# Routing and shared expert in one stage: weights fetched whole, the choice of experts one phase ahead of its sending, and gate/up, h and the residual by halves

**Profiler page.** How to read it: one execution, slowest core, us unless ns; L and a number is a source line. 1 busy time by engine, 2 the same in 40 slices (tenths; PEclk the granted TensorE clock), 3 DMA queues, 4 the chain that set the end, 5 groups by cost and what they waited for, 6 DMA issues and landing times. The chain is left out here.

```text
span 3412.9 us, 53673 instructions
## 1 busy us (share of the span) xinstructions
PE 2959.8 (87%) x14990; PEld 2455.7 (72%) x14991; DVE 1694.4 (50%) x3021; ACT 1400.0 (41%) x2168; POOL 1012.9 (30%) x1244
## 2 busy tenths in 40 slices
PE   7899979996995799637769999999999999999980
PEld 6777768985874577435547888888888778888870
DVE  3222257755761245545625555555556555555536
ACT  2122246653431345321005455555555555555532
POOL 1000000000220011316742444444444445444434
PEclk9999989966997899868889999999999999999995
DMA  3234254434654122333247878888888888888846
GB/s 127 79 117 160 108 222 151 147 116 162 197 160 139 59 68 81 124 108 100 74 153 257 234 227 252 238 243 258 241 266 257 251 254 235 248 234 247 230 105 215
DMA packets 197848, 609.67 MB, mean 179 GB/s; under 512 B 35001, under 2 KB 67258, under 8 KB 168050
## 3 DMA queue, kind: packets, MB, share of 16 engines
q1 hardware_dynamic: 134482, 382.02, 32.1%
q0 software_dynamic: 55312, 186.49, 22.8%
q10 hardware_dynamic: 7952, 39.85, 3.0%
HBM read 437.88 MB, written 170.39 MB: 178 GB/s over the span
## 5 line engine op out<-in xcount | busy, mean ns | idle before, releaser
L101 PE MATMUL exp_gu<-exp_gu_hi,exp_xt_hi 128*128 x1280 | 515.3, 403 | 7.0 <-DVE exp_gu_lo L2186 5.4
L103 PE MATMUL exp_gu<-exp_gu_hi,exp_xt_lo 128*128 x1280 | 502.5, 393 | 0.0
L102 PE MATMUL exp_gu<-exp_gu_lo,exp_xt_hi 128*128 x1280 | 500.3, 391 | 0.0
L2186 DVE TENSOR_TENSOR exp_gu_lo<-exp_raw_gu,exp_gu_hi (+1 forms) x128 | 293.7, 2295 | 166.8 <-ACT exp_gu_hi L2124 166.8
L2252 POOL TENSOR_TENSOR exp_gate_tile<-exp_gate_tile 128x1 f32<-128x1 f32 x160 | 91.2, 570 | 770.1 <-DMA acc<-exp_out,exp_put_rows 545.9
L101 PEld LDWEIGHTS exp_gu<-exp_gu_hi,exp_xt_hi 128*128 128x128 f32 x1280 | 243.1, 190 | 52.5 <-issue 7.6
L2253 POOL DMA_INDIRECT acc<-exp_out,exp_put_rows x160 | 270.3, 1690 | 32.0 <-issue 26.0
L103 PEld LDWEIGHTS exp_gu<-exp_gu_hi,exp_xt_lo 128*128 128x128 f32 x1280 | 241.3, 188 | 52.5
L101 PE MATMUL exp_y<-exp_dn_hi,exp_ht_hi 128*128 x640 | 264.7, 414 | 15.7 <-ACT exp_out L2148 12.3
L102 PEld LDWEIGHTS exp_gu<-exp_gu_lo,exp_xt_hi 128*128 128x128 f32 x1280 | 242.0, 189 | 45.4
L2196 DVE TENSOR_TENSOR exp_xt_lo<-exp_tp,exp_xt_hi 128x1024 fp32r<-128x1024 f32 x161 | 197.2, 1225 | 117.0 <-ACT exp_xt_hi L2135 116.6
(11 more groups left out here) (325 smaller groups left out, 6361.8 us busy)
## 6 DMA issues: line engine op xcount, KB each, us to landing
exp_raw_gu<-in_exp_gate SPq DMA_DIRECT2D x64, 1024.0 KB, 5.2
exp_raw_gu<-in_exp_up SPq DMA_DIRECT2D x64, 1024.0 KB, 7.7
exp_raw_dn<-in_exp_down SPq DMA_DIRECT2D x64, 1024.0 KB, 11.0
qt<-proj_out ACTq DMA_DIRECT2D x12, 1024.0 KB, 6.0
kt<-proj_out ACTq DMA_DIRECT2D x12, 1024.0 KB, 6.0
attn_q_t<-qt SPq DMA_DIRECT2D x12, 1024.0 KB, 6.4
attn_k_t<-kt SPq DMA_DIRECT2D x12, 1024.0 KB, 8.7
attn_v_t<-v SPq DMA_DIRECT2D x12, 1024.0 KB, 11.0
```

The lines of the kernel that those rows point to most:

```text
L101: pe.matmul(out, a_hi, b_hi, start=first, stop=False)
L102: pe.matmul(out, a_hi, b_lo, start=False, stop=False)
L103: return pe.matmul(out, a_lo, b_hi, start=False, stop=last)
L2186: dve.tensor_tensor(by_chunk(gu_lo, s, part), raw_chunk(s, part), f32(by_chunk(gu_hi, s, part)), ALU.subtract).then_inc(gu_cut, 1)
```

**Starting point.**

| what | value |
|---|---|
| median of three runs | 3407.87 us (3402.72 to 3418.66) |
| profiled execution | 3414.47 us, span 3412.9 us |
| TensorE, busy share of the span | 87% |
| VectorE, ScalarE, GpSimd | 50%, 41%, 30% |
| first row transpose of the stage | 1437.68 us |
| first gate/up product of the shared expert | 1559.93 us |
| last residual of the shared expert | 1771.38 us |
| TensorE busy, 1475 to 1500 us | 5.90 of 25 us |
| TensorE busy, 1550 to 1575 us | 23.64 of 25 us |
| GpSimd waits for the last step of the placement | 20.1 us, once |

**Computes.**

```python
scores = sigmoid(hf @ w_router)                       # (2048, 64)
biased = scores + router_bias
group_score = top_k(biased by group of 8, 2).sum      # best 4 of 8 groups stay
idx = top_k(where(expert_mask, biased, -1e30), 8)
gates = scores[idx] / scores[idx].sum * 2.5
# the pairs (token, expert) are sorted by expert, padded to blocks of 128, and run expert by expert
routed = sum over the chosen experts of gate * ((silu(x @ exp_gate[e]) * (x @ exp_up[e])) @ exp_down[e])
shared = (silu(hf @ sh_gate) * (hf @ sh_up)) @ sh_down
x = layer_norm(alpha * x + routed + shared)
```

**Modification.** The ring of three weight buffers goes. `sh_down` comes in one transfer and `sh_gate` and `sh_up` in two, issued by ScalarE while it works on the second and third row tiles; they land in tiles of their own or in the space that later holds the residual rows and the outputs. They are cut in six pieces (four of gate/up, two of down), ScalarE's part after row tiles 6 to 11, and residual rows are fetched after the last piece is cut. Row tiles for the router have three buffers instead of two.

`pick(1)` stands ahead of the first phase; within phase i VectorE runs `send(i+1)`, the gating of the first half of h, `pick(i+2)`, and the gating of the second half. `ranks` of groups 2 and 3 run in the down products of the phase before, into another PSUM bank. `up` takes the gate and up chunk of one half of h, then those of the other, and signals each. `down` fills one half of the 1024 columns after the other, and the residual is added by halves. The scratch of `send` lies in the weights' raw tile and not in the output buffers.

```diff
-        sp_w = Splitter(st, D, 3)
+        XA = 3
...
-        sp_w.add(sh_gate, gu_hi[:, :, 0:HID], gu_lo[:, :, 0:HID])
-        gu_cut = sp_w.add(sh_up, gu_hi[:, :, HID:], gu_lo[:, :, HID:])
-        dn_cut = sp_w.add(sh_down, dn_hi, dn_lo)
+        dn_raw = st.sb("dn_raw", [P, HC, D])
+        rows_io = st.sb("rows_io", [P, 4, D])
+        gu_raw = rows_io[:, :, :].rearrange("p u d -> p (u d)").rearrange("p (k n) -> p k n", k=KC)
+        gu_parts, dn_parts = 4, 2
...
-        xa = st.sb("xa", [P, 2, D])
-        xr = st.sb("xr", [P, 2, D])
-        out = st.sb("out", [P, 2, D])
+        xa = st.sb("xa", [P, XA, D])
+        xr, out = rows_io[:, 0:2, :], rows_io[:, 2:4, :]
...
-        picked = out[:, :, :].rearrange("p u d -> p (u d)").rearrange("p (t k e) -> p t k e", k=TOPK, e=E)
+        picked = dn_raw[:, :, :].rearrange("p c d -> p (c d)").rearrange("p (t k e) -> p t k e", k=TOPK, e=E)
...
-        rank = tb
+        def rank(g):
+            return tb(g) if g < 2 else ps[:, 5, 0:J * E]
+
...
-                sp_w.cut_lo(pool)
+                for n in range(gu_parts + dn_parts):
+                    raw, hi, lo = weights(n)
+                    pool.wait_ge(w_hi_cut, n + 1)
+                    pool.tensor_tensor(lo, raw, f32(hi), ALU.subtract).then_inc(w_cut, 1)
...
-                    if n >= 6:
-                        sp_w.load(sp, 2 * (n - 6), 2 * (n - 6) + 2)
-                load_a(NT)
-                load_a(NT + 1)
+                for n in range(NT, NT + XA):
+                    load_a(n)
+                sp.wait_ge(w_cut, gu_parts + dn_parts)
...
-                    for c in range(2 * HC):
-                        for k in range(KC):
-                            last = product(pe, gu[:, c, :], gu_hi[:, k, c * P:(c + 1) * P], gu_lo[:, k, c * P:(c + 1) * P],
-                                           xg_hi[:, s, k, :], xg_lo[:, s, k, :], k == 0, k == KC - 1)
-                        if c == 2 and between < NG:
-                            ranks(between)
-                    last.then_inc(gu_ready, 1)
+                    for half in range(HC):
+                        for c in (half, HC + half):
+                            if c == 3 and 1 <= i < NG - 1:
+
+                                pe.wait_ge(slot_ready, i + 2)
+                            for k in range(KC):
+                                last = product(pe, gu[:, c, :], gu_hi[:, k, c * P:(c + 1) * P],
+                                               gu_lo[:, k, c * P:(c + 1) * P], xg_hi[:, s, k, :], xg_lo[:, s, k, :],
+                                               k == 0, k == KC - 1)
+                        last.then_inc(gu_ready, 1)
+                        if i == 0 and half == 0:
+                            ranks(1)
...
-                        pe.wait_ge(h_ready, i + 1)
-                        pe.wait_ge(slot_ready, min(i + 2, NG))
-                    if n:
-
-                        pe.wait_ge(out_ready, n)
-                    for c in range(HC):
-                        for m in range(2):
+                        pe.wait_ge(h_ready, 2 * (i + 1))
+                        if i == 0:
+                            pe.wait_ge(slot_ready, 2)
+                    for m in range(2):
+                        if n:
+
+                            pe.wait_ge(out_ready, 2 * n + m - 1)
+                        for c in range(HC):
...
+                        if j == 1 and i + 2 < NG:
+                            ranks(i + 2)
...
+                def split(n):
+                    if n < dn_parts:
+                        act.wait_ge(dn_loaded, 16)
+                    else:
+                        act.wait_ge(gu_loaded, 32)
+                    raw, hi, lo = weights(n)
+                    act.activation(hi, raw, ACT.Copy).then_inc(w_hi_cut, 1)
...
-                    if n >= 7:
-                        sp_w.cut_hi(act, 2 * (n - 7), 2 * (n - 7) + 2)
+                    if n == 2:
+                        for m, dram in enumerate((sh_gate, sh_up)):
+                            act.dma_start(gu_raw[:, :, m * HID:(m + 1) * HID], dram.rearrange("(k p) n -> p k n", p=P))\
+                                .then_inc(gu_loaded, 16)
+                    if n == 1:
+                        act.dma_start(dn_raw[:, :, :], sh_down.rearrange("(c p) n -> p c n", p=P)).then_inc(dn_loaded, 16)
+                    if 6 <= n < 6 + gu_parts + dn_parts:
+                        split(n - 6)
...
-                def silu(i):
-                    dve.wait_ge(sg_ready, i + 1)
-                    s.then(dve.tensor_tensor(sg[:, :, :], sg[:, :, :], gu[:, 0:HC, :], ALU.mult))
-                    dve.tensor_tensor(sg[:, :, :], sg[:, :, :], gu[:, HC:2 * HC, :], ALU.mult).then_inc(h_product, 1)
-                    dve.wait_ge(hh_ready, i + 1)
-                    dve.tensor_tensor(h_lo[:, :, :], sg[:, :, :], f32(h_hi[:, :, :]), ALU.subtract).then_inc(h_ready, 1)
+                def silu(i, half):
+                    n = 2 * i + half
+                    dve.wait_ge(sg_ready, n + 1)
+                    s.then(dve.tensor_tensor(sg[:, half, :], sg[:, half, :], gu[:, half, :], ALU.mult))
+                    dve.tensor_tensor(sg[:, half, :], sg[:, half, :], gu[:, HC + half, :], ALU.mult).then_inc(h_product, 1)
+                    dve.wait_ge(hh_ready, n + 1)
+                    dve.tensor_tensor(h_lo[:, half, :], sg[:, half, :], f32(h_hi[:, half, :]), ALU.subtract)\
+                        .then_inc(h_ready, 1)
...
-                    dve.scalar_tensor_tensor(out=out[:, n % 2, :], in0=xr[:, n % 2, :], scalar=ALPHA, in1=acc[:, :],
-                                             op0=ALU.mult, op1=ALU.add).then_inc(out_ready, 1)
+                    for m in range(2):
+                        cols = slice(m * 512, (m + 1) * 512)
+                        dve.wait_ge(acc_ready, 2 * n + m + 1)
+                        dve.scalar_tensor_tensor(out=out[:, n % 2, cols], in0=xr[:, n % 2, cols], scalar=ALPHA,
+                                                 in1=acc[:, cols], op0=ALU.mult, op1=ALU.add).then_inc(out_ready, 1)
...
+                pick(1)
                 for i in range(NG):
                     if i + 1 < NG:
-                        pick(i + 1)
                         send(i + 1)
-                    silu(i)
+                    silu(i, 0)
+                    if i + 2 < NG:
+                        pick(i + 2)
+                    silu(i, 1)
```

More of the change, by code:

```diff
@@ L1489, in stage_route_and_shared, with weights @@
         ps = st.ps("ps", [P, 8, 512])
-        (a_loaded0, a_loaded1, r_loaded0, r_loaded1, ta_ready, ta_hi, ta_lo, gu_ready, sg_ready, hh_ready, h_ready,
+        a_loaded = [st.sem(f"a_loaded{u}") for u in range(XA)]
+        gu_loaded, dn_loaded, w_hi_cut, w_cut = (st.sem(n) for n in ("gu_loaded", "dn_loaded", "w_hi_cut", "w_cut"))
+        (r_loaded0, r_loaded1, ta_ready, ta_hi, ta_lo, gu_ready, sg_ready, hh_ready, h_ready,
          acc_ready, out_ready, stored0, stored1, link) = (st.sem(n) for n in (
-             "a_loaded0", "a_loaded1", "r_loaded0", "r_loaded1", "ta_ready", "ta_hi", "ta_lo", "gu_ready",
+             "r_loaded0", "r_loaded1", "ta_ready", "ta_hi", "ta_lo", "gu_ready",
              "sg_ready", "hh_ready", "h_ready", "acc_ready", "out_ready", "stored0", "stored1", "link"))
-        a_loaded, r_loaded, stored = [a_loaded0, a_loaded1], [r_loaded0, r_loaded1], [stored0, stored1]
+        r_loaded, stored = [r_loaded0, r_loaded1], [stored0, stored1]
+        def weights(n):
+            if n < dn_parts:
+                return dn_raw[:, n, :], dn_hi[:, n, :], dn_lo[:, n, :]
+            k = slice((n - dn_parts) * KC // gu_parts, (n - dn_parts + 1) * KC // gu_parts)
+            return gu_raw[:, k, :], gu_hi[:, k, :], gu_lo[:, k, :]
         (consts, bias_loaded, chosen_ready, rank_ready, slot_ready, count_ready, nblk_ready, incl_ready, past_ready,
@@ L1565, in load_a @@
                 def load_a(n):
-                    if n >= 2:
-                        sp.wait_ge(ta_ready, n - 1)
+                    if n >= XA:
+                        sp.wait_ge(ta_ready, n - XA + 1)
                     t = fetched[n]
-                    sp.dma_start(xa[:, n % 2, :], x_dram[t * P:(t + 1) * P, :]).then_inc(a_loaded[n % 2], 16)
+                    sp.dma_start(xa[:, n % XA, :], x_dram[t * P:(t + 1) * P, :]).then_inc(a_loaded[n % XA], 16)
                 def load_r(n):
                     if n >= 2:
-                        sp.wait_ge(out_ready, n - 1)
+                        sp.wait_ge(out_ready, 2 * (n - 1))
                     t = shared_tiles[n]
@@ L1580, in store @@
                     t = shared_tiles[n]
-                    sp.wait_ge(out_ready, n + 1)
+                    sp.wait_ge(out_ready, 2 * (n + 1))
                     sp.dma_start(acc_dram[t * P:(t + 1) * P, :], out[:, n % 2, :]).then_inc(stored[n % 2], 16)
@@ L1607, in _ @@
                 for n in range(NT):
-                    if NT + 2 + n < len(fetched):
```

(68 more changed lines are left out.)

**Predicted.** The prediction took row transfers queued behind weights to bound the first half, then VectorE, and TensorE's waits for h the second. Gains of 25 and about 19 us made 3408 less 44, 3364 us, between 3343 and 3384.

**Effect.** Faster: a run takes 1.2% less time than it did.

| | before | after |
|---|---|---|
| median of four runs each | 3409.95 us (3402.72 to 3418.66) | 3369.34 us (3364.83 to 3374.30) |
| ratio | | 0.9876, 95% interval 0.9859 to 0.9894 |
| profiled execution, span | 3414.47, 3412.9 us | 3364.83, 3362.9 us |
| start of the first row transpose | 1437.68 us | 1434.14 us |
| from there to the first gate/up product | 122.25 us | 98.21 us |

The median fell by 40.6 us (3409.95 less 3369.34); beside the 3407.80 us that the kernel before took in seven later runs it is 38.5 us. In the pair of profiled executions the first part of the stage is 24.0 us shorter and the four phases of the shared expert are 22.5 us shorter; everything behind is equal to 0.1 us. The 3.5 us that lie ahead of the first transpose belong to code that was not changed.

A forecast was written before the change was run, and what follows sets the result against it.

The forecast's parts named there:

- First part, forecast 25 us earlier: Router's fetch of sixteen row tiles: taking weights out of the row queue and a third row buffer end it 25 us earlier.
- this half bound by transfers: Router's row fetch: TensorE waits 80.6 us for row tiles, because row loads queue behind weight loads awaiting a three-buffer ring.
- The terms of VectorE's pace: First part after the change: VectorE sets the pace with choice 10.3 us, sending 12.9, eight cuts with transposes about 18.
- The third row buffer: Router's row fetch: rows get a third buffer, counted within the 25 us gain, with no size of its own.
- About 3 us for early rows beside 3 MB of weights: First part: early row loads run slower beside 3 MB of weights, costing some 3 us.
- Waits for h: 6 us worse in the first phase, then 4.5, 9 and 2 better: Four phases: TensorE's 41.0 us wait for h changes by these amounts, as first-chunk gate work hides under the second.
- The residual by halves, about 10 us less what the stores take: Down products: 8.9 us of waits and the last eight tiles' lengthened rhythm return about 10 us, part lost to two-deep stores.
- 19 were forecast: Second half, the phases: h waits and residual by halves together gain about 19 us.
- The other side: Strongest way to no gain: bunched weights delay rows and cuts, early h waits lengthen 10 us; time about 3412 us.
- GpSimd's scatters: GpSimd's scatters start earlier too and should stay ahead of TensorE's end; no size given.
- The sum, 44 us: Whole kernel: 3408 less 44 is 3364 us; everything behind the stage only moves.

**Why the forecast held, and which of its terms were off.**

The main cause is the way in which the shared expert's weights were fetched. In the kernel before they came in 18 pieces through three buffers on the queue that also fetched the rows. Each row tile stood behind a piece that waited for a buffer, and ScalarE cut the pieces that held the buffers only after the row tile before, so the last eight tiles came 8 to 9 us apart, once 15. With the fetch changed and the whole of the phases left as it was, the kernel took 3383.4 us beside 3407.8 us in the same runs, 24.4 us of the 38.5 to 40.6 that the full change gained. What in the new fetch does it, the queue of its own, the whole transfers or the earlier cuts, was not separated; the third row buffer was, and does nothing. The rest came from the order of VectorE's work in the phases and from the halves of h and of the residual: with each of these taken away by itself the phases took 10.6, 6.5 and 6.1 us more in the traces, and the kernel 7.6, 2.4 and 3.8 us more by the medians, which by themselves would settle none of the three.

- **First part, forecast 25 us earlier.** Right in the total, and in part by luck. First transpose to first gate/up product fell from 122.25 to 98.21 us. The forecast named what would set the pace afterwards, VectorE, and the trace shows it: TensorE waits 15.5 us for a cut behind the choice of group 0, and 13.9 us behind its sending, and for no row tile of the last eight. The Trainium skill, "DMA: Bandwidth & Descriptors", section "Issuing engines are not separate DMA queues", says that transfers started by different engines run on the same 16 DMA engines and mix. By that rule the second queue adds no bandwidth. The traces agree: DMA was busy for only 38% of the first part before and 49% after, so what went was a wait in SyncE's order of work and no shortage of transfer. Where the forecast calls this half bound by transfers, only the reason that it gives behind it, row loads behind weight loads, was right.
- **The terms of VectorE's pace.** The forecast took 10.3 us for one choice, 12.9 for one sending and about 18 for eight cuts. In the changed kernel the choice of group 0 took 14.7 us, its sending 14.2 and the eight cuts 14.8, 43.7 us in all where 41.2 were counted. The choice grew because two of its operations took 2.5 us each, instead of 0.42, while GpSimd cut the bunched weights; TensorE waited behind it, so these 4.5 us are in the time. No run cut the weights at another place. The forecast gave no size for the logits and ranks beside these terms, and its 25 us is not their sum.
- **The third row buffer.** The forecast counted it as part of the cure. With two buffers the changed kernel took 3369.8 us instead of 3369.3, so it did nothing that can be seen.
- **About 3 us for early rows beside 3 MB of weights.** About right. From the first transpose to the start of the first choice the kernel before took 34.6 us, the changed kernel 36.1, and five more kernels with the same fetch between 37.0 and 40.8, so 1.4 to 6.2 us more.
- **Waits for h: 6 us worse in the first phase, then 4.5, 9 and 2 better.** Right. They went from 11.4 to 16.8, from 11.4 to 7.3, from 12.2 to 3.5 and from 6.0 to 3.5 us: 5.4 worse, then 4.0, 8.7 and 2.5 better. The reason given, that gate work of the first chunk hides under the second, was only half of it. With the choice a phase ahead but h in one piece, TensorE waited 35.1 us in all, and with h in halves but the choice, ranks and sending placed as before it waited 40.5, against 31.2 with both and 41.0 with neither. The order does most, and the halves of h pay only where VectorE has no choice to make in the phase; where it has one, one piece was 0.6 us better. These figures come from one trace of each kernel.
- **The residual by halves, about 10 us less what the stores take.** This term was sized too high. With the residual and the down product in one piece again the phases took 6.1 us more, and TensorE's wait for the residual was 8.8 us instead of 2.4. The forecast added a shorter rhythm of the last eight tiles to a wait that already was that rhythm, and VectorE then waited 9.1 us for stores before it could write again.
- **A term that was not in the sum.** TensorE's busy time in the four phases fell from 159.7 to 154.9 us for the same 700 matmuls, with the granted clock up from 0.89 to 0.91. After each of the four waits for h both kernels ran for some us at or near the lower of its two levels, 1.2 GHz: in the first phase of the changed kernel the granted clock was 0.50 from 1573.9 to 1577.1 us, with down products 0.43 us apart after 16.8 us of idling, and 1.00 from 1577.8 to 1590 us, with products 0.23 us apart. The Trainium skill, "TensorE: Matmul & The Clock Gate", section "What's actually happening", says that the slow state is the default and that activity lifts it; these rows agree. Busy time times the missing share of the granted clock, added up over stretches of 1 us, is 10.67 us before and 8.05 after, so by this estimate the clock is 2.6 of the 4.8 us; where the others come from stays open. That less waiting brings this is not shown either: with h in halves and the order of before TensorE waited 40.5 us for h and was busy for 155.4, with the new order and h in one piece it waited 35.1 and was busy for 157.0. In the traces the phases gained 22.5 us where 19 were forecast: 9.8 of waits for h, as forecast, 6.5 of waits for the residual instead of 10, 1.4 of other idle time, and these 4.8, which the forecast did not have. That they make up for the residual is luck.
- **The other side.** The forecast's way to no gain was that the bunched weights would delay rows and cuts, and that a choice between the halves of h would lengthen early waits by 10 us. The second happened at half that size and in the first phase only (5.4 us). The first cost 1.4 to 6.2 us ahead of the first choice, and 4.5 us within it while GpSimd cut the weights.
- **GpSimd's scatters.** The forecast had them ahead of TensorE's end. They were: GpSimd's last wait, for the end of the placement, was 18.9 us long, beside 20.1 before.
- **The sum, 44 us, against 40.6.** The profiled pair shows 46.6 us in the stage, the medians 40.6. Kernels that share the code of the first part took between 98.2 and 102.3 us for it, and the profiled execution of the changed kernel is the shortest of these; single executions also lie 16 us apart for the kernel before (3402.7 to 3418.7 us) and 9 for the changed one (3364.8 to 3374.3). The part behind the phases, which no kernel changed, took between 1637.4 and 1642.5 us. By the medians the new fetch gave 24.4 us, with about 6 us of noise to either side, and the phases 14.1 (3383.4 less 3369.3); by the traces of the pair it was 24.0 and 22.5. So the phases may be the term that came out short of its 19 us. Only one execution of each kernel has a trace, so this stays open.

**What to carry to other kernels.**

In this kernel a queue that was shared by a stream with a deadline and a stream that waits for its own buffers ran at the pace of the latter. Look for a load whose issue waits for a consumer, and ask what stands behind it. When an engine's order of work makes another wait, move a piece of that work to a phase where it is off the path before cutting work into halves; in this kernel halves of h paid only where the engine was not already late. Look too at what runs beside a chain that sets the pace: weights cut by GpSimd in one bunch made VectorE's choice 4.5 us longer here. And size an overlap by the wait that the trace shows for it, once, then ask which wait (here the stores) stands next.

**What the runs showed of the hardware that was not expected.**

VectorE's choice of group 0 in the changed kernel stands beside GpSimd's cuts of the weights (VectorE's and GpSimd's timelines), and the same operations stand in the choice of group 1 with no cut beside them:

```profile
1471.11 2.35 POOL L1557 TENSOR_TENSOR shared_dn_lo<-shared_dn_raw,shared_dn_hi 128x1024 fp32r<-128x1024 f32 x1 [6.17 <-ACT shared_dn_hi L1797]
1473.42 4.83 POOL L1557 TENSOR_TENSOR shared_gu_lo<-shared_rows_io,shared_gu_hi 128x1024 fp32r<-128x1024 f32 x2
```

```profile
1473.57 2.48 DVE L1866 TENSOR_TENSOR shared_beats<-shared_gsum 128x256 f32<-128x256 f32 x1
1475.98 2.55 DVE L1867 TENSOR_TENSOR shared_top<-shared_gsum 128x256 f32<-128x256 f32 x1
...
1523.97 0.42 DVE L1866 TENSOR_TENSOR shared_beats<-shared_gsum 128x256 f32<-128x256 f32 x1
1524.31 0.42 DVE L1867 TENSOR_TENSOR shared_top<-shared_gsum 128x256 f32<-128x256 f32 x1
```

Two operations of 0.42 us took 2.48 and 2.55 us, each about as long as one of GpSimd's cuts. The traces of all six kernels with the new fetch show it, with 2.48 and 2.55 or 2.56 us. The first large operation of the sending started during another cut and took 3.6 us instead of 2.3. The choice's first operation of largest values (2.27 us) and the cuts of row tiles, which read PSUM (1.23 us), also ran beside GpSimd's cuts and took no longer. That one engine holds up the other is read from this agreement in time; no run moved the cuts.

The first part of the stage took 98.2, 98.6 and 99.2 us in three kernels and 102.3 in three others, with the same instructions in it but for the number of row buffers in one. From the start of the first choice on, all took 61 to 62 us, and the whole difference lay ahead of it, in how early tiles landed and at which clock TensorE ran when they did. The transposes of the eighth tile, in the changed kernel and in the one with the residual in one piece (TensorE's timeline of each):

```profile
1461.19 1.07 PE L1636 MATMUL shared_ps<-all_ident,shared_xa 128*128 128x128 f32 x8 [0.76 <-DVE shared_xg_lo L1826]
```

```profile
1462.39 1.94 PE L1636 MATMUL shared_ps<-all_ident,shared_xa 128*128 128x128 f32 x8 [0.76 <-DVE shared_xg_lo L1826]
```

The same eight transposes after the same short wait took 1.07 us in one and 1.94 us in the other: the upper level of the clock and the lower one. From there to the start of the first choice it was 9.0 us in the one and 11.3 in the other. Here the length of a part that TensorE enters after long idling differed by up to 4.1 us from one kernel's trace to another's with nearly the same code, and a change worth that much can't be read from one pair of traces.
